# Two attention branches beside gate products: another order of the TensorE, ScalarE and VectorE work inside a step, and eight gate pieces moved to the end of the stage

## The reference, cut to what the change touches

The whole is two transformer blocks over 1024 positions. The change lies in the second block, where two kinds of causal attention of 4 heads (head dimension 64, 8 query tiles of 128 each) are computed while a large gate projection runs beside them.

## Time and profile before

| | |
|---|---|
| time, median of 3 runs | 3273.18 us (3271.26 to 3274.01) |
| profiled execution: its own time, its span | 3274.01 us, 3272.2 us |
| mean granted TensorE clock | 0.983 |
| TensorE matmul busy | 3115.6 us, 95% of the span |
| VectorE busy | 2147.7 us, 66% |
| ScalarE busy | 1077.9 us, 33% |
| GpSimd busy | 975.6 us, 30% |

### The profile page before, as it was taken

How to read it: one execution, slowest core, us unless ns; L and a number is a source line. 1 busy time by engine, 2 the same in 40 slices (tenths; PEclk the granted TensorE clock), 3 DMA queues, 4 the chain that set the end, 5 groups by cost and what they waited for, 6 DMA issues and landing times. The chain is left out here.

```text
span 3272.2 us, 42007 instructions
## 1 busy us (share of the span) xinstructions
PE 3115.6 (95%) x16974; PEld 2676.8 (82%) x16974; DVE 2147.7 (66%) x2576; ACT 1077.9 (33%) x1559; POOL 975.6 (30%) x642
## 2 busy tenths in 40 slices
PE   8999999999899899999998999999899999999997
PEld 7997888999788897878867996666777886888875
DVE  5535665444566638898457554666767666887788
ACT  2113333101233414221022221556423543444634
POOL 2320001333100023552224322110242443554565
PEclk9999999999999999999999999999999999999998
DMA  3120000211100013333331003321452444455443
GB/s 139 46 62 13 22 1 14 79 46 46 40 19 11 1 39 119 136 122 103 101 132 52 1 1 97 91 59 36 170 200 68 156 156 148 148 171 173 153 153 122
DMA packets 114352, 282.13 MB, mean 86 GB/s; under 512 B 15298, under 2 KB 21058, under 8 KB 114144
## 3 DMA queue, kind: packets, MB, share of 16 engines
q1 hardware_dynamic: 110848, 274.73, 25.4%
q10 hardware_dynamic: 3312, 4.72, 0.4%
HBM read 237.37 MB, written 41.42 MB: 85 GB/s over the span
## 5 line engine op out<-in xcount | busy, mean ns | idle before, releaser
L4043 PE MATMUL psum<-x,w_hi 128*128 128x512 f32 x2016 | 627.0, 392 | 8.3 <-DVE x L4014 3.2
L199 POOL CAST w_hi<-w_raw 128x1024 fp32r<-128x1024 f32 x98 | 107.8, 1100 | 1595.0 <-PE psum L212 952.5
L4043 PEld LDWEIGHTS psum<-x,w_hi 128*128 128x128 f32 x2016 | 379.0, 189 | 93.0 <-issue 6.9
L4043 PE MATMUL psum<-x,w_lo 128*128 128x512 f32 x1008 | 393.5, 390 | 0.0
L3928 POOL TENSOR_TENSOR w_lo<-w_sum,w_hi 128x512 fp32r<-128x512 f32 x180 | 251.5, 1404 | 332.8 <-ACT w_hi L3922 332.8
L1061 PE MATMUL psum<-h,w_hi 128*128 128x512 f32 x1024 | 330.8, 405 | 19.1 <-PEq L126 8.4
L203 POOL TENSOR_TENSOR w_lo<-w_raw,w_hi 128x1024 fp32r<-128x1024 f32 x98 | 260.7, 2660 | 14.7 <-DVE y L1876 6.9
L1061 PEld LDWEIGHTS psum<-h,w_hi 128*128 128x128 f32 x1024 | 190.9, 192 | 64.9 <-issue 17.8
L4043 PEld LDWEIGHTS psum<-x,w_lo 128*128 128x128 f32 x1008 | 190.0, 188 | 40.1
L212 PE MATMUL psum<-hn_hi,w_hi 128*128 128x348 f32 x864 | 189.0, 327 | 15.9 <-DVE hn_lo L409 14.3
L1061 PE MATMUL psum<-h,w_lo 128*128 128x512 f32 x512 | 203.3, 397 | 0.0
(11 more groups left out here) (498 smaller groups left out, 6899.6 us busy)
## 6 DMA issues: line engine op xcount, KB each, us to landing
w_raw<-in_w_mlp SPq DMA_DIRECT2D x169, 256.0 KB, 2.9
norm_factor<-in_w_mlp SPq DMA_DIRECT2D x87, 256.0 KB, 2.9
w_raw<-in_w_mlp SPq DMA_DIRECT2D x42, 512.0 KB, 3.5
w_raw<-in_w_in SPq DMA_DIRECT2D x36, 512.0 KB, 3.5
w_raw<-in_w_gates SPq DMA_DIRECT2D x32, 512.0 KB, 4.2
gates_kept<-gate_stage SPq DMA_DIRECT2D x64, 256.0 KB, 2.1
gates<-gates_kept SPq DMA_DIRECT2D x32, 512.0 KB, 3.3
w_raw<-in_w_out SPq DMA_DIRECT2D x24, 512.0 KB, 3.5
```

The source lines that it names most:

```text
L199: self.core.nc.gpsimd.tensor_copy(self.hi[:, g % 2], self.raw[:, g % 2]).then_inc(self.hi_done, 1)
L4043: last = self.core.nc.tensor.matmul(out, one[:, k, :], other[:, k, :], start=(group == 0 and k == 0 and part == 0), stop=(group == second ...
```

```diff
-    LEAD = 4
+    LEAD, WIDE = 4, 24
...
     def pieces(i):
-        return 2 if i < count else 0
+        if i in range(WIDE, WIDE + 4):
+            return 0
+        return 2 if i < count else 4 if i < count + 2 else 0
...
                     value_transposes(*values[i], i)
-                    gates.tensor(pe, pieces(i))
+                gates.tensor(pe, pieces(i))
+                if i in values:
                     pe.wait_ge(v_saved, value_order.index(values[i]) + 1)
                 elif paired:
                     outputs(i - 4)
                 if 2 <= i < count + 2:
                     transposes(i - 2)
-                if i not in values:
-                    gates.tensor(pe, pieces(i))
...
                 if i in values:
                     save_values(*values[i])
-                if i >= 2:
-                    act.wait_ge(probT_done, i - 1)
-                    if i >= 4:
-                        act.wait_ge(out_done, outputs_until(i - 4))
-                    nc.scalar.activation(probT[:, i % 2]..., core.psum[:, 4:6, :]...,
-                                         ACT.Copy).then_inc(probT_saved, 1)
                 if stick(i - 1):
                     lg = prob[:, (i - 1) % 3, 0:width(i - 1)]
                     act.wait_ge(stick_free, number(i - 1) + 1)
...
                     nc.scalar.activation(prob[:, i % 3, 0:width(i)], scores(i), ACT.Exp, bias=nmx[:, b],
                                          accum_out=total[:, b]).then_inc(fox_exp, 1)
+                if i >= 2:
+                    act.wait_ge(probT_done, i - 1)
+                    if i >= 4:
+                        act.wait_ge(out_done, outputs_until(i - 4))
+                    nc.scalar.activation(probT[:, i % 2]..., core.psum[:, 4:6, :]...,
+                                         ACT.Copy).then_inc(probT_saved, 1)
...
                 if pieces(i) and sum(pieces(n) for n in range(i + 1)) % KT == 0:
                     gates.vector(dve)
+                if i >= 4 and i % 2 == 0:
+                    dve.wait_ge(out_done, i - 2)
+                    for n in range(2):
...
+                        nc.vector.tensor_copy(ybr[...], core.psum[64 * n:64 * n + 64, 6, 0:P]).then_inc(out_saved, 1)
                 if stick(i):
...
-                if i >= 4 and i % 2 == 0:
-                    dve.wait_ge(out_done, i - 2)
-                    for n in range(2):
...
-                        nc.vector.tensor_copy(ybr[...], core.psum[64 * n:64 * n + 64, 6, 0:P]).then_inc(out_saved, 1)
```

More of the change, by code:

```diff
@@ L2173, in _ @@
                     save_values(*values[i])
-                if i >= 2:
-                    act.wait_ge(probT_done, i - 1)
-                    if i >= 4:
-                        act.wait_ge(out_done, outputs_until(i - 4))
-                    nc.scalar.activation(probT[:, i % 2].rearrange("p t n -> p (t n)")[:, 0:width(i - 2)],
-                                         core.psum[:, 4:6, :].rearrange("p a n -> p (a n)")[:, 0:width(i - 2)],
-                                         ACT.Copy).then_inc(probT_saved, 1)
                 if stick(i - 1):
@@ L2191, in _ @@
                                          accum_out=total[:, b]).then_inc(fox_exp, 1)
+                if i >= 2:
+                    act.wait_ge(probT_done, i - 1)
+                    if i >= 4:
+                        act.wait_ge(out_done, outputs_until(i - 4))
+                    nc.scalar.activation(probT[:, i % 2].rearrange("p t n -> p (t n)")[:, 0:width(i - 2)],
+                                         core.psum[:, 4:6, :].rearrange("p a n -> p (a n)")[:, 0:width(i - 2)],
+                                         ACT.Copy).then_inc(probT_saved, 1)
         @block.vector
@@ L2220, in _ @@
                     gates.vector(dve)
+                if i >= 4 and i % 2 == 0:
+                    dve.wait_ge(out_done, i - 2)
+                    for n in range(2):
+                        x = i - 4 + n
+                        hd, j = head(x), tile(x)
+                        row = (BR_FOX if fox(x) else BR_STICK) + hd // 2
+                        nc.vector.tensor_copy(ybr[64 * (hd % 2):64 * (hd % 2) + 64, row, j * P:(j + 1) * P],
+                                              core.psum[64 * n:64 * n + 64, 6, 0:P]).then_inc(out_saved, 1)
                 if stick(i):
```

## The result

The changed kernel takes 3297.2 us (median of 4 runs, 3296.25 to 3301.5) against 3273.6 us before: 1.0072 times the time before, with a 95% interval of 1.0054 to 1.009. It is slower by 23.6 us where 8 us less were forecast.

What follows compares the result with a forecast made beforehand. The prediction took TensorE, with latency of chains through VectorE and ScalarE, to bound the attention stage. Waits at -9 us and moved pieces at +0.2 us were summed to about -8 us: 3265.5 us, range 3257 to 3276 us.

Steps and rivals of the forecast that it cites:

- The change can win only from 23.1 us of idle time: Attention stage: TensorE's matmuls are busy 238.92 of 262.00 us, all work is kept, so gain comes only from 23.1 idle us.
- With gate pieces ahead of outputs and transposes about 9 us of waits go: TensorE: gate pieces fill most of the 8.8 us before outputs and some small waits before transposes; about -9 us.
- The exponentials no longer stand behind the copy, so they come earlier: ScalarE: copies stand 68.1 us for transposes with exponentials queued behind; moving the copy frees them, within the -9 us.
- a late copy as its rival: Copy behind a waiting exponential: outputs wait +8.8 us, end +3.7 us; 3282 us, half 3277; slower by over 0.2%: chance 0.17.
- The moved pieces are nearly a wash, +0.2 us: Eight gate pieces moved from wide steps to the stage's end: 3.5 us given back, 3.7 us added, together +0.2 us.
- the 3.5 us that the wide steps were to give back: Wide steps: taking the eight pieces out gives back perhaps 3.5 of their 5.5 us, since the latency chain then shows.
- The end was forecast at 3.7 us: Stage end: the eight pieces fill the 1.85 us wait before the last transposes and add the other 3.7 us.
- Fuller engines at the end may warm what follows: Stage end: pieces moved there may warm what comes after; no size given.
- The two gate pieces read as 1.4 us: TensorE: two gate pieces take about 1.4 us, read from 2299.14 to 2300.77; the basis for eight pieces.
- the 5.5 us for eight: TensorE: the eight moved gate pieces take 5.5 us of work.

## Why the prediction was wrong

**The main cause of the measured 23.6 us is the ScalarE copy moved behind the exponentials together with the VectorE eviction moved ahead of the score work.** Putting back the copy alone took the kernel from 3297.2 to 3281.7 us, putting back the eviction alone to 3280.3 us, and putting back both to 3280.2 us. So together they cost 17 us; either of them without the other costs, beside the rest of the change, no more than these runs can tell from nothing. With the gate pieces left where they were, the two moves cost even more: 3295.9 us with them and 3271.3 us without, against 3273.0 us before. In the changed kernel the waits show a ring through four places: VectorE evicts the old outputs first and waits for TensorE (23.6 us in total, up to 4.2 us at a time); the maximum stands behind it; the exponential waits for the maximum (38.7 us); the copy stands behind the exponential; TensorE's next transposes wait for the copy (8.7 us, none of note before), and its outputs come behind that. Either edit put back takes the exponential's wait for the maximum down to about 7 us. What the ring costs beside the moved pieces is idle time: TensorE stood still for 30.1 us of the stage, and for 17.2 us with both edits put back, with about 11 us lost by a low clock in both.

**The second cause is the eight gate pieces that were moved, through TensorE's clock.** In the kernel before, with nothing but the pieces moved, the time went from 3273.0 to 3284.8 us. The pieces were the filler while TensorE waited for VectorE: at the first fall of the clock, its wait for the subtraction behind a scan of 3.06 us grew from 0.98 to 2.37 us. Without them TensorE was busy for 0.63 of 3 us and its granted clock fell from 1.00 to 0.50 (2.4 to 1.2 GHz) for the following matmuls. The Trainium skill, in "TensorE: Matmul & The Clock Gate", section "HAM oscillation — how this bites in real kernels", describes the same course with waits on DMA: a wait between groups of matmuls sends the clock down, the next group starts cold, and so on with each group. By that rule, the trace agrees in the course, with VectorE's subtraction in the place of the DMA, but not in how often: with the pieces moved the clock was down in three stretches of the stage (near 2147, 2162 and 2200 us), and other waits left it at 1.00. That the clock is a cost and not only a companion is shown by 24 useless matmuls added in those steps, with the copy put back: 5.5 us more work, and the kernel took 3281.0 us where it had taken 3281.7, with 3.1 us of the stage lost by the low clock instead of 8.3. Inside the whole change this second cause doesn't add up with the first: putting back only the pieces left the kernel at 3295.9 us, because the ring made waits, and low clocks, at other places (12.3 us lost by the clock in that stage).

Point by point:

- *The change can win only from 23.1 us of idle time.* The number, taken over 262 us, holds 3.4 us outside the stage; inside it TensorE was idle for 19.7 us. The use of it was wrong: it bounds the gain and not the loss. The stage lost 10.4 us by more idle time and about 10 us by matmuls at half clock.
- *With gate pieces ahead of outputs and transposes about 9 us of waits go.* This step failed in its size. TensorE's new order alone gave 3271.3 us, a ratio of 0.9992 (0.9982 to 1.0001). The wait before outputs fell from 8.8 to 6.2 us and the one before scores rose from 4.5 to 5.6 us: six matmuls moved in front of one wait are missing in front of the next.
- *The exponentials no longer stand behind the copy, so they come earlier.* This step failed in its sign and is the largest miss. The 68.1 us in which ScalarE stood at its copy were not time lost (with TensorE's new order alone they grew to 93.1 us, and the kernel took no longer). ScalarE had nothing better to do, since the stick-breaking exponential needs VectorE's scan and subtraction and the forgetting one its maximum. The order before used this time for the copy; moved behind, the copy inherits both waits. The copy alone, moved in the kernel before, cost 19.4 us, and ScalarE waited 71.8 us for the subtraction instead. The prediction named a late copy as its rival and put it down with a wait before outputs that doubles. The time went that way, but the new wait stands before the transposes (15.2 us in that run), and outputs stayed at 9.3 us.
- *The VectorE eviction* got no term in the sum. It was the other half of the ring.
- *The moved pieces are nearly a wash, +0.2 us.* This step failed. No row stood behind the 3.5 us that the wide steps were to give back, and nothing came back: alone, the moved pieces cost 11.7 us, most of it by the clock. The end was forecast at 3.7 us and measured at 3.5 us in the changed kernel, but that is luck. With the pieces alone moved the end took 1.8 us more than before (19.7 against 17.9 us); beside the new TensorE order, with copy and eviction put back, it took 4.5 us more than with that order alone (20.0 against 15.5 us).
- *Fuller engines at the end may warm what follows.* This came true: the last fourteen output matmuls took 1.09 us at a clock of 1.00, and 1.97 us at 0.50 before. But the clock was thought of only where it might help. It was at 1.00 up to the last 4 us of the stage before, and what kept it there was being moved.
- *The sums.* The two gate pieces read as 1.4 us take 1.63 us between the two times given (2299.14 to 2300.77); four in one step of the changed kernel took 2.86 us, so the 5.5 us for eight are near. The terms -9 and +0.2 us add up to -8.8 and not -8 us, and the rival's, +8.8 and +3.7 us, to about 3286 and not 3282 us. None of this changes the outcome.

One thing stays open: why the copy alone costs 19.4 us beside the old TensorE order and only 0.8 us beside the new order and the moved pieces. The traces suggest that the gate pieces, standing ahead of the transposes, cover the late copy (the wait of the transposes for it is 3.6 us there, 15.2 us with the old order), but the two edits alone in one kernel were not run, nor was the eviction alone.

## What to carry to other kernels

A long wait of an engine that isn't the bottleneck is no reason to reorder it: ask what the instruction that you put first is itself waiting for, and what the one that you put last will hold up. Write the chain once around through all engines before moving a copy or an eviction. What a move costs depends on what stands beside it: the copy alone cost 19.4 us in the old TensorE order and next to nothing beside the new order and the moved pieces, until the eviction was moved too. So try moves apart and together. Independent matmuls that fill the waits of the bottleneck hold its clock as well: taking 5.5 us of them from the stretch with the longest waits, and doing them later, cost 11.7 us here.

## What the runs showed of the hardware

VectorE's scan takes very different times for one shape. These lines are of the changed kernel:

```profile
2108.24 2.37 POOL L203 TENSOR_TENSOR w_lo<-w_raw,w_hi 128x1024 fp32r<-128x1024 f32 x1
2108.34 2.82 DVE L2238 TENSOR_TENSOR_SCAN rest<-one,soft 128x256 f32<-128x256 f32 x1
```

Elsewhere the same scan of 128x256 takes 0.69 us. Here it began 0.10 us after a GpSimd subtraction and ended 0.55 us after it. In the kernel before, the same scan began 0.15 us ahead of such a subtraction; it took 0.69 us, and the subtraction 2.72 us, where two others there, which began first, took 2.35 us:

```profile
2112.10 0.69 DVE L2229 TENSOR_TENSOR_SCAN rest<-one,soft 128x256 f32<-128x256 f32 x1
2112.25 2.72 POOL L203 TENSOR_TENSOR w_lo<-w_raw,w_hi 128x1024 fp32r<-128x1024 f32 x1
```

The 128x768 scan takes 1.76 us alone and 3.07 to 3.53 us in the kernel before, where it began after such a subtraction. With only the pieces moved, one of the long ones (3.06 us) stood ahead of the vector subtraction that TensorE waited for when the clock fell; in the kernel before, the scan at that place was as long. The Trainium skill, in "SBUF — State Buffer", section "SBUF: two separate sides", says that VectorE and GpSimd share a pair of ports as an exclusive lock: where a VectorE instruction has two SBUF inputs and the GpSimd one reads SBUF, the one that starts first keeps the pair for its whole length, and the other is blocked. By that rule, the trace agrees: in both pairs of lines it is the one that began second that grew. DMA was busy at some of the same moments, and no run here took either away.
